# Page loads, weight loads in flight, buffer homes and the order of the sample's steps, changed in a decoder layer

**Profiler page.** One profiled execution on the slowest core, in us unless ns is written; L12 is line 12 of the kernel. 1 busy time (PEld: TensorE's weight loads), 2 busy tenths in 40 slices (PEclk: granted clock), 3 DMA queues, 4 the chain that ended last, 5 costly groups with the idle time before them and its releaser, 6 DMA issues.

```text
span 330.0 us, 10804 instructions; the slowest of 8 cores (317.7 to 330.0 us)
## 1 busy us (share of the span) xinstructions
PE 261.1 (79%) x4775; PEld 228.7 (69%) x4775; DVE 142.2 (43%) x520; ACT 66.8 (20%) x177; POOL 44.1 (13%) x66
## 2 busy tenths in 40 slices
PE   0064989899992889999999999995788787749585
PEld 0033768788891678987978878785788777749475
DVE  1062112269210050824522576744378977771111
ACT  2053121330000120111024252531211011021111
POOL 3000203333323410000400050400000000001000
PEclk9999999999998768999999997999599999999986
DMA  7999799979799091996979969988888899869881
GB/s 152 329 338 345 262 256 284 267 244 273 238 281 333 23 321 39 252 298 229 322 225 319 331 164 259 267 276 305 277 270 291 298 303 296 270 238 274 297 271 43
DMA packets 24239, 85.47 MB, mean 259 GB/s; under 512 B 3204, under 2 KB 3652, under 8 KB 24192
## 3 DMA queue, kind: packets, MB, share of 16 engines
q1 hardware_dynamic: 21744, 78.06, 75.4%
q0 software_dynamic: 2448, 6.72, 6.5%
HBM read 83.52 MB, written 1.25 MB: 257 GB/s over the span
## 4 chain that ended last, share of the span: by engine, by line
PE 53%; DMA 31%; issue 9%; DVE 2%; SPq 2%; ACT 1%; DVEq 0%; ACTq 0%; POOLq 0%
DMA pbuf<-in_cache,pidx 20%; PE ps L999 14%; DMA raw<-in_weights 10%; PE ps L643 9%; PE ps L1017 5%; PE ps L540 4%; PE ps L590 3%; PE ps L871 3%; PE ps L947 2%; PE ps L857 2%; DMA vm<-in_weights 2%; SPq L411 1%; PE ps L730 1%; PE ps L880 1%; PE ps L785 1%
## 5 line engine op out<-in xcount | busy, mean ns | idle before, releaser
L590 PE MATMUL ps<-hbuf,raw 128*128 128x257 f32 (+1 forms) x128 | 31.4, 406 | 0.0
L590 PEld LDWEIGHTS ps<-hbuf,raw 128*128 128x128 f32 x128 | 25.7, 204 | 4.4
L453 POOL DMA_INDIRECT pbuf<-in_cache,pidx x16 | 16.4, 1023 | 66.2 <-DMA pbuf<-in_cache,pidx 43.4
L546 PE MATMUL ps<-raw,sc 128*32 128x128 f32 x256 | 10.8, 325 | 14.4 <-DMA raw<-in_weights 14.4
L1044 ACT ACTIVATE hbuf<-ps 128x352 f32<-128x352 f32 (+1 forms) x23 | 9.4, 428 | 53.3 <-PE ps L999 51.9
L546 PEld LDWEIGHTS ps<-raw,sc 128*32 128x32 f32 x256 | 8.1, 129 | 17.0 <-issue 14.2
L1044 ACT ACTIVATE modw<-ps 128x128 f32<-128x128 f32 (+2 forms) x18 | 6.3, 351 | 66.6 <-PE ps L652 29.8
L999 PE MATMUL ps<-lbuf,raw 128*64 128x68 f32 x352 | 13.1, 232 | 4.3 <-issue 4.3
L540 PE MATMUL ps<-raw,sc 128*32 128x128 f32 x384 | 16.0, 274 | 0.0
L999 PEld LDWEIGHTS ps<-lbuf,raw 128*64 128x64 f32 x352 | 12.2, 145 | 4.7 <-issue 4.7
L643 PEld LDWEIGHTS ps<-raw,hbuf 128*128 128x128 f32 x128 | 14.4, 192 | 1.1 <-issue 1.1
(11 more groups left out here) (458 smaller groups left out, 592.6 us busy)
## 6 DMA issues: line engine op xcount, KB each, us to landing
raw<-in_weights SPq DMA_DIRECT2D x82, 512.0 KB, 8.2
mbuf<-in_weights SPq DMA_DIRECT2D x10, 512.0 KB, 5.8
fm<-in_weights SPq DMA_DIRECT2D x10, 512.0 KB, 5.5
pbuf<-in_weights SPq DMA_DIRECT2D x6, 512.0 KB, 5.9
kN<-in_weights SPq DMA_DIRECT2D x5, 512.0 KB, 14.6
dt<-in_weights SPq DMA_DIRECT2D x5, 512.0 KB, 6.0
xbuf<-in_xT SPq DMA_DIRECT2D x4, 513.0 KB, 10.0
wbuf<-in_weights SPq DMA_DIRECT2D x4, 512.0 KB, 4.6
```

The lines of the kernel that those rows point to most:

```text
L453: V.indirect_dma_start(pg[:, j, :], None, cache, bass.IndirectOffsetOnAxis(ap=pidx[:, j:j + 1], axis=0))\
L546: last = mm(ps[strips[k % 4], 6 + c % 2, i * P:(i + 1) * P], sc[:, k, :], chunk(item, i * KD + k), start=(k < 4), stop=(k >= 4))
L590: last = mm(ps[:, b, 0:cols.stop - cols.start], chunk(item, k), h[:, k, cols], start=(k == 0), stop=(k == KD - 1))
```

**Old kernel.**

| | before |
|---|---|
| median of 3 | 333.55 us (333.01 to 335.77) |
| profiled execution, its own time | 331.83 us |
| its span (slowest core, core 2) | 330.0 us |
| spans of the 8 cores | 317.7 to 330.0 us |
| TensorE busy (matmuls) | 261.1 us, 79% |
| VectorE, ScalarE, GpSimd busy | 43%, 20%, 13% |
| moved | 85.47 MB, mean 259 GB/s |
| chain that ended last | PE 53%, DMA 31%, issue 9% |
| of it, DMA of cache pages | 20% |
| of it, DMA of weights into `raw` | 10% |

**Task.**

```python
mod = silu(c) @ ada_w + ada_b                      # 6 * 1024 modulation values
h = rmsnorm(x, g1) * (1 + sc1) + sh1
nq, nkv, ng, mqkv, mif, mo, pu = split_cols(h @ w_in)
o_nsa = nsa(nq, nkv, ng)     # compressed blocks, 16 selected blocks of 64, window of 512; gated sum
o_m = sigmoid(mo) * mlstm(mq, mk, mv, ig, lf, state)
o_p = pool_mix(pu, ...)
x = x + gt1 * (concat(o_nsa, o_m, o_p) @ w_out)
h2 = rmsnorm(x, g2) * (1 + sc2) + sh2
a, b = split(causal_conv3(h2 @ w_up))
x = x + gt2 * ((silu(a) * b) @ w_down)
y = rmsnorm(x, gf)
# for the sample: past_k = cache_k[page_table], past_v = cache_v[page_table]
```

**Change tried.** Pages 8 to 15 are gathered with three in flight instead of two (three semaphores in turn). Loads 74 to 87 are no longer bound to three in flight (only to the ring of nine), 88 to 98 and from 110 on stay at three, and 99 to 109 are bound to two. Seventeen of the twenty homes join at other load numbers, most of them later ones. `sample_flips` stands ahead of the probabilities' turn in step 1, without its last three products, which are a function of their own now (`sample_heads`) at its old place; `sample_values` goes to just behind the scores of step 2, and `sample_turn` from step 3 to step 2. One semaphore is merged into another.

```diff
--- before.py
+++ after.py
@@ -85,14 +85,15 @@
     _n += CHUNKS[_item[0]]
 NSLOT = _n // KD
 RING = 9
-PAGES_AHEAD = 2
+PAGES_AHEAD = 3
+LATE_PAGES = 8
 EARLY_SLOT = {FIRST[("in", t)] // KD: t for t in EARLY}
 PLACE = [g - sum(e < g for e in EARLY_SLOT) for g in range(NSLOT)]
 
 
-NEW_HOMES = {36: "rows", 48: "compressed", 56: "keys", 57: "decay", 62: "weights", 63: "values", 64: "squares", 68: "gates", 82: "selected",
-             83: "selected_too", 84: "pages", 85: "first_pages", 86: "second_pages", 87: "strips", 88: "window_keys",
-             89: "mask", 90: "windows", 91: "rest_of_mask", 92: "values_too", 93: "turned"}
+NEW_HOMES = {36: "rows", 48: "compressed", 59: "decay", 60: "keys", 62: "squares", 63: "values", 64: "weights", 69: "gates",
+             79: "selected", 80: "selected_too", 85: "first_pages", 86: "pages", 87: "second_pages", 88: "window_keys", 89: "strips",
+             90: "mask", 92: "windows", 93: "rest_of_mask", 96: "turned", 97: "values_too"}
 HOME, PREV = [], []
 _free = deque((i, None) for i in range(RING))
 for _r in range(NSLOT - len(EARLY)):
@@ -320,7 +321,6 @@
         poolp_ready, kct_done, kct_read, pcs_done, pc_ready, pc_exp, pcw_ready, pcT_done, pcT_read, pcv_done = (
             sem(n) for n in ("poolp_ready", "kct_done", "kct_read", "pcs_done", "pc_ready", "pc_exp", "pcw_ready", "pcT_done",
                              "pcT_read", "pcv_done"))
-        even_heads_done = sem("even_heads_done")
         qk_done, mx_ready, p_exp, p_ready, t_done, pt_ready, pv_done, o_ready = (
             sem(n) for n in ("qk_done", "mx_ready", "p_exp", "p_ready", "t_done", "pt_ready", "pv_done", "o_ready"))
         saz_ready, sln_ready, sarg_ready, sexp_ready, srow_ready, smix_ready, state_ready = (
@@ -365,7 +365,12 @@
         B4_GATE = 216
         UPS = FC // 2
         H2_PARTS = (slice(0, 2), slice(2, 4), slice(4, KD))
-        IN_FLIGHT = 3
+        LATE_OUT, EARLY_UP, LATE_UP = 88, 99, 110
+
+        def in_flight(r):
+
+            return RING if r < LATE_OUT else 2 if EARLY_UP <= r < LATE_UP else 3
+
 
         late = [modw[:, 0, P * (1 + c % 2):P * (2 + c % 2)] for c in range(NADA)]
         ADA_STEP = {0: 10, 1: 11}
@@ -384,13 +389,13 @@
         @block.sync
         def _(sp):
             home_free = {"rows": [(rows_ready, 1)], "keys": [(wj_ready, 4)], "decay": [(wj_ready, 4)], "weights": [(num_done, 1)],
-                         "values": [(num_done, 1)], "squares": [(num_done, 1)], "gates": [(new_done, 1)],
+                         "values": [(num_done, 1)], "squares": [(num_done, 1)], "gates": [(new_done, 2)],
                          "compressed": [(kv_out, 16), (poolp_ready, 1)], "mask": [(mx_ready, 10)], "selected": [(spT_done, 1)],
                          "selected_too": [(spT_done, 1)], "pages": [(spv_done, 1)], "first_pages": [(spv_done, 1)],
                          "second_pages": [(spv_done, 1)], "strips": [(soT_done, 1), (ada_folded, NADA), (vrow_folded, 1)],
                          "window_keys": [(win_out, 32), (spv_done, 1)], "rest_of_mask": [(mx_ready, 2 * NP), (kct_done, 1)],
                          "values_too": [(pv_done, NP), (v_out, 16)], "turned": [(pv_done, NP), (state_ready, 1)],
-                         "windows": [(qk_done, 2 * NP), (new_done, 1), (kv_out, 16)]}
+                         "windows": [(qk_done, 2 * NP), (new_done, 2), (kv_out, 16)]}
 
             def load_slot(g):
                 if g in EARLY_SLOT:
@@ -403,11 +408,9 @@
                 elif r >= RING:
                     for done, n in home_free[HOME[r]]:
                         sp.wait_ge(done, n)
-                if g >= slot_of(("up", 0)):
-
-                    sp.wait_ge(landed[(r - IN_FLIGHT) % RING], 16 * ((r - IN_FLIGHT) // RING + 1))
-                elif r >= RING:
-                    sp.wait_ge(landed[r % RING], 16 * (r // RING))
+                if r >= RING:
+                    first = r - in_flight(r)
+                    sp.wait_ge(landed[first % RING], 16 * (first // RING + 1))
                 sp.dma_start(home[HOME[r]], wst[g].rearrange("p (k n) -> p k n", k=KD)).then_inc(landed[r % RING], 16)
 
             sp.dma_start(par[:, :], par_d).then_inc(par_landed, 16)
@@ -448,8 +451,9 @@
             pool.wait_ge(idx_ready, 1)
             wait_slot(pool, slot_of(("ada", 2), 4 * KD - 1))
             for j in range(NPG):
-                if j >= PAGES_AHEAD:
-                    pool.wait_ge(pages_landed[j % PAGES_AHEAD], 16 * (j // PAGES_AHEAD))
+                first = j - (PAGES_AHEAD if j >= LATE_PAGES else 2)
+                if first >= 0:
+                    pool.wait_ge(pages_landed[first % PAGES_AHEAD], 16 * (first // PAGES_AHEAD + 1))
                 V.indirect_dma_start(pg[:, j, :], None, cache, bass.IndirectOffsetOnAxis(ap=pidx[:, j:j + 1], axis=0))\
                     .then_inc(pages_landed[j % PAGES_AHEAD], 16)
                 if j == 3:
@@ -804,11 +808,11 @@
                 for hh in (0, 2, 1, 3):
                     r, t = hr[hh % 2], hh // 2
                     if hh == 1:
-                        pe.wait_ge(even_heads_done, 1)
+                        pe.wait_ge(new_done, 1)
                     mm(ps[0:1, 7, 180 + hh:181 + hh], mqo[r, t, NQ:X], fm[r, FM[T_MK + t], S:T], start=True, stop=True)
                     last = mm(ps[0:1, 7, 184 + 65 * hh:249 + 65 * hh], mqo[r, t, NQ:X], cst[r, t, :], start=True, stop=True)
                     if hh == 2:
-                        last.then_inc(even_heads_done, 1)
+                        last.then_inc(new_done, 1)
                 last.then_inc(new_done, 1)
 
             pe.wait_ge(imp_in, 1)
@@ -901,19 +905,22 @@
 
                 pe.wait_ge(sp_ready, 1)
                 pe.wait_ge(vc_read, 1)
-                pe.wait_ge(srow_ready, 1)
+                pe.wait_ge(vrow_read, 1)
                 for n in range(NPG + ST + 1):
                     nc.tensor.transpose(ps[:, 7, 8 * n:8 * n + 8], flipped[n], ident[0:8, 0:8])
                 nc.tensor.transpose(ps[0:1, 7, 168:176], sall[:, PAST:PAST + 1], ident[0:8, 0:8])
                 nc.tensor.transpose(ps[0:1, 7, 176:184], swin[:, S:S + 1], ident[0:8, 0:8])
-                mm(ps[:, 7, 472:496], con_("ones", rows=8), sdiag[:, :, :].rearrange("p j r -> p (j r)"), start=True, stop=True)
-
+                mm(ps[:, 7, 472:496], con_("ones", rows=8), sdiag[:, :, :].rearrange("p j r -> p (j r)"), start=True, stop=True).then_inc(spT_done, 1)
+
+            def sample_heads():
+                pe.wait_ge(spT_read, 1)
+                pe.wait_ge(srow_ready, 1)
                 for t in range(2):
                     mm(ps[:, 7, 200 + t:201 + t], hrow[:, 2 * t:2 * t + 2, :].rearrange("p h d -> p (h d)"), con_("ones", 0, 1, 1), start=True, stop=True)
                 mm(ps[:, 7, 208:208 + 264], con_("ones", rows=1), brw[:, :], start=True, stop=True).then_inc(spT_done, 1)
 
             def sample_values():
-                pe.wait_ge(spT_read, 1)
+                pe.wait_ge(spT_read, 2)
                 pe.wait_ge(vwin_landed, 16)
                 pe.wait_ge(bv_landed, 16)
                 parts = [(pg[:, c, 3 * P:4 * P], P) for c in range(NPG)] + [(vwin[:, c, :], P) for c in range(ST)]
@@ -953,8 +960,12 @@
             for k in range(NP + 2):
                 if k < NP:
                     scores(k)
+                if k == 2:
+                    sample_values()
                 if k in ADA_STEP:
                     products(ADA_STEP[k])
+                if k == 1:
+                    sample_flips()
                 if k - 1 in ADA_STEP:
                     folds(ADA_STEP[k - 1])
                 if k == 0:
@@ -967,10 +978,8 @@
                 if k >= 2:
                     values(k - 2)
                 if k == 1:
-                    sample_flips()
+                    sample_heads()
                 elif k == 2:
-                    sample_values()
-                elif k == 3:
                     sample_turn()
                 elif k >= 4:
                     out_rows(OUT_ORDER[k - 4])
@@ -1154,7 +1163,7 @@
             act.wait_ge(win_scored, 1)
             copy(swin[:, 1:S], ps[0:NH, 7, 1:S]).then_inc(win_read, 1)
             ada_rows(8)
-            act.wait_ge(new_done, 1)
+            act.wait_ge(new_done, 2)
             copy(vc[0:NCB, :], ps[0:NCB, 7, 16:16 + P]).then_inc(vc_read, 1)
             ada_rows(9)
             act.wait_ge(kct_done, 1)
@@ -1202,7 +1211,7 @@
                     for g, b in enumerate((5, 2)):
                         act.wait_ge(pcT_done, g + 1)
                         copy(pcT[:, g, :], ps[0:NCP, b, 0:G * NQ]).then_inc(pcT_read, 1)
-                elif k == 3:
+                elif k == 2:
                     act.wait_ge(spv_done, 1)
                     copy(so4, ps[:, 7, 0:P]).then_inc(so_ready, 1)
                 if 1 <= k <= NP:
@@ -1445,7 +1454,7 @@
             V.tensor_tensor(hN[:, :, :], num[:, :, 0:HD], den[:, :].unsqueeze(2).broadcast_to([NQ, 4, HD]), ALU.mult).then_inc(hN_ready, 1)
```

(13 more changed lines are left out.)

**Predicted.** Pages were taken to bound the kernel up to 105 us, weights from 310 us. From 333.55 us, 5.5 us came off for pages and 0.5 us net was added for loads: about 328.5 us, range 324.0 to 333.0.

**After the run.** The kernel now needs 1.5% more time.

| | before | changed |
|---|---|---|
| median, 18 runs each | 332.65 us (328.78 to 335.80) | 333.56 us (330.11 to 348.11) |
| ratio to the kernel before | | 1.0147, 95% interval 1.0077 to 1.0216 |
| profiled execution, its own time | 331.83 us | 332.26 us |
| span of the slowest core | 330.0 us (core 2) | 330.5 us (core 3) |
| TensorE busy on that core | 261.1 us | 277.1 us |

A forecast was written before the change was run, and what follows sets the result against it.

The forecast's parts named there:

- Step 1, the third page: Start on the pages: three in flight take about 25 us, not 32, cutting TensorE's 7.85 us wait; 5.5 us gained.
- Step 2, homes by release and free flight before load 88: Attention stage: with the earlier sample turn, a dozen loads start 1 to 3 us sooner, mattering only at the end; 1 us.
- from 310 us the weights bound it: End of the kernel: TensorE waits 5.27 and 5.12 us for loads, three in flight, about 1.75 us a load.
- Step 3, the bound of two: Loads 99 to 109: 2.0 us a load instead of 1.75 gives back 2 to 3 us, partly regained through shorter pauses.
- The way to a slower kernel that the prediction named: Attention and up stages: longer pauses, loads starved by 0.7 us each, no page gain; near 338 us; slower by over 1% 0.07.
- the rival: Theory B of the experiments: lower granted clock in up and down stages, not the bound, is the cause; no chance given.

**Why the prediction was wrong.**

Forecast were 328.5 us, 1.5% faster. Measured was a ratio of 1.0147 (1.0077 to 1.0216) on the first chip, 1.003 there by medians, and 1.001 and 1.0067 on two others.

**The main cause.** Two things together. The gain is missing, because the third page load in flight, which was to bring 5.5 us, brings nothing. And the bound of two loads in flight for loads 99 to 109 costs some 2 us, more than the whole rest of the change gains. In every kernel that had it, loads 88 to 117 took 60.6 to 61.6 us (66.5 us where it stood to the end), in every kernel without it 54.0 to 54.6 us: the stream of weights loses 6 to 7 us, and on the first chip its rate from 228 to 265 us fell from 270 to 293 GB/s to 210 to 237. Taken out of the changed kernel, the bound gave back 1.8 us by medians (2.0 by undisturbed ones) on one chip; on another it was 3.0 us by medians, 0.5 us by undisturbed ones and nothing by the ratios (1.0010 with it, 1.0018 without). The rest of the change then lay at 1.0018 and 1.0025 of the kernel before, no different from it. Put alone into the kernel before, it cost 5.5 us by medians (340.40 against 334.92 us) but 1.9 us in the two undisturbed executions. Put on 41 loads instead of 11, it made 1.053.

**Step 1, the third page: 5.5 us. It failed, and is the largest miss.** The pause of 7.85 us that it was to shorten was read on the slowest core alone. In that same execution one other core paused 7.50 us and one 1.27 us, and five did not pause at all, among them one whose span was 329.4 us against 330.0. So in the very execution that the forecast was read from, the gain for the chip was capped at 0.6 us. With the third page alone the kernel took 337.29 us beside 337.23 us, ratio 1.0009 (0.9952 to 1.0065). The forecast was right that the pages come sooner: with three in flight GpSimd issued the last one at 84.9 us, with two at 93.1 us. It was wrong that TensorE waits for them: in both of these kernels TensorE started on the pages at 103.4 us on the mean of the cores, and no core paused. The pause isn't seen on any core in the nine traces from the other two chips, two of them with two pages in flight.

**Step 2, homes by release and free flight before load 88: 1 us. Nothing measured.** Fifteen of the twenty homes moved (not seventeen, as was said of the change), twelve of them to later loads. The earlier start was there: load 88 was issued 5.3 us earlier on the mean of the cores. It did not reach the end, because the step rests on a misreading: the 5.27 and 5.12 us at the end of the kernel before are how long two loads took, and were taken for waits of TensorE. TensorE stood 0.46 us for the second and not at all for the first; with 0.44 us for one more load that is 0.9 us in all on that core, and nothing on six of the eight cores, the one of 329.4 us among them. So "from 310 us the weights bound it" did not hold for the chip, and loads that start sooner had almost nothing to shorten. In both traces of the changed kernel with only the bound of two taken out, TensorE waited for no weights from 228 us on; it set the end itself, with its pauses. With all bounds as in the kernel before, page, homes and sample's order together came to 1.0016 (0.9952 to 1.0080).

**Step 3, the bound of two: 2 to 3 us given back, partly won again. Right in kind, mis-sized in the stream.** It was worked out with 2.0 us a load, as if a load took 4.0 us with two in flight. It takes about 4.7 us, against 5.4 us with three: 2.35 us a load instead of 1.8, and over eleven loads 6 us, which is what the issue rows show. The return through shorter pauses was right: between 250 and 272 us, while these loads come in and no core waits for weights, TensorE's pauses fell from 5.2 to 2.8 us on one chip and from 3.6 to 1.2 us on another. The weight waits come later, after most of the lead is used up. In time the step cost about 2 us and the one before it gained nothing, where a net of 0.5 us for both was forecast.

**The way to a slower kernel that the prediction named** had three parts: longer pauses by free flight before load 88, a starved up stage at 0.7 us a load, and no gain by the pages. The second and the third happened (0.5 to 0.6 us a load; nothing by the pages). The first isn't seen. It was given 338 us and a chance of 0.07, which was too little for what only two rows of one core stood against.

**The clock, the rival, and what stays open.** On cores 2 and 3 of the profiled changed kernel the granted clock stood at 0.81 from 242 us nearly to the end, where it was 1.00 and 0.97 between 245 and 305 us before. It is a level of its own in the records of these traces, beside 0.5 and 1.0. TensorE was busy 272.1 and 277.1 us on these two cores instead of 261.1 and 263.9, and the second is the slowest core; its pauses shrank at the same time from 15.8 to 4.8 us. The other six cores never stood at 0.81 in that execution, and one of them ended at 329.8 us against 330.5, so the chip hardly lost by it there.

Over many executions the clock goes with the bound on both other chips. Of undisturbed executions its mean was 0.922 with the bound, 0.928 without and 0.927 in the kernel before on one, and 0.907, 0.914 and 0.913 on the other. That is 0.6 to 0.7% of clock beside 0.1 to 0.6% of time. It leaves two ways in which the bound may cost: TensorE waits for weights, or TensorE runs slower because it pauses less. The traces don't choose. On the mean of the cores, pauses and weight waits from 228 us on came to the same sum with the bound and without (16.9 and 17.0 us on one chip, 16.2 and 15.6 on the other), while TensorE was busy 2.7 and 1.0 us longer with it. But the chip's time is set by the slowest core, and that one waited 8.6 us for weights on one chip and 0.2 us on the other. A kernel that held the clock and changed the bound wasn't tried. So that the bound costs is shown by what its removal and its spreading did; how it costs, and how much of the first chip's 1.5% is the bound, stays open.

**What to carry to other kernels.**

Before a wait on the slowest core is counted as gain, look at the same wait on the other cores: the next slowest core that doesn't have it caps the gain. A load's time in the chain is how long the load took; how long the engine stood for it is in the engine's own row (here 5.12 and 0.46 us). Fewer loads in flight don't make each load shorter in proportion; take both durations from rows, or assume the duration stays, before the rate is worked out. When a stream is given a lead in one stage, ask which engine sets the end once that lead is there.

**What the runs showed of the hardware that was not expected.**

TensorE's pauses come in step. In the up and down stages of the kernel before, the chain of the slowest core reads:

```profile
262.69 4.00 PE ps L999 x127
266.69 1.36 issue
268.05 4.00 PE ps L999 x128
272.06 1.64 issue
```

After every 128 matmuls, with their 128 weight loads 256 instructions, TensorE stands for up to 2.7 us, in the middle of a tile whose weights are there; 18.1 us a core between 236 and 318 us. The Trainium skill, "Runtime: NRT & Kernel Launch", section "Instruction fetch mechanics", says that an engine's instructions are brought in blocks of 256 by the sequencer's own DMA queue, and calls the cost of a block boundary mostly hidden. The trace agrees with the block of 256; it does not agree with "mostly hidden", as the pauses come to 18.1 of 330 us while three weight loads are in flight.

That the pauses are instruction fetches is shown by the packets in the same trace. Its page lists them as a queue of their own, of 16 KB each:

```profile
q8 instruction: 37, 0.61, 0.8%
```

Of the 107 pauses between 236 and 318 us on the eight cores of the kernel before, 106 end 1.2 to 1.65 us after such a packet has landed (median 1.42 us); if the pauses had nothing to do with the packets, about 8% would. In the other ten traces it is 773 of 781. Of TensorE's other waits there, mostly for weights, 13 of 255 do.

With the stream of weights thinner the pauses were shorter: two loads in flight instead of three took them from 5.2 to 2.8 us and from 3.6 to 1.2 us between 250 and 272 us, where nothing else kept TensorE waiting. That it is the weight loads that hold the fetches up is argued from this, not shown. A packet itself took 1.0 to 1.1 us on the mean between 236 and 318 us, with the bound and without it, so the time would have to be lost before the packet starts, and the traces don't show when a fetch is asked for.

A granted clock of 0.81 comes to cores in pairs. In the profiled changed kernel on the first chip it stood on cores 2 and 3 for 84 and 82 us and never on cores 0 and 1 of the same die (cores 0 to 3). In every profiled execution the two cores of a pair (0 and 1, 2 and 3, 4 and 5, 6 and 7) were within 9 us of each other in their time at 0.81, while the pairs differ much more: in one, 45, 72 to 75, 71 and 111 to 113 us.
